# SSM tables on another engine, and the direct products behind the first projections

**Profile.** How to read it: one execution, slowest core, us unless ns; L and a number is a source line. 1 busy time by engine, 2 the same in 40 slices (tenths; PEclk the granted TensorE clock), 3 DMA queues, 4 the chain that set the end, 5 groups by cost and what they waited for, 6 DMA issues and landing times.

```text
span 2297.9 us, 28359 instructions
## 1 busy us (share of the span) xinstructions
PE 1970.1 (86%) x12062; PEld 1112.9 (48%) x12062; DVE 606.9 (26%) x1313; ACT 368.4 (16%) x787; POOL 356.9 (16%) x280
## 2 busy tenths in 40 slices
PE   4999969988898754999969888888849989998898
PEld 4567444434443224445634333333317767765775
DVE  2144341111111114212532111111125132035852
ACT  2133220000000002012321000000011130041131
POOL 0024330000000102012521000000012042040120
PEclk8999979999999986999979999999978999999899
DMA  9348139999999966322747999999964423417221
GB/s 368 108 161 298 73 111 415 426 424 424 425 426 425 426 263 226 91 83 91 277 151 292 425 425 421 425 423 421 424 252 149 155 76 127 162 48 214 74 85 55
DMA packets 139084, 594.36 MB, mean 259 GB/s; under 512 B 19332, under 2 KB 30612, under 8 KB 105024
## 3 DMA queue, kind: packets, MB, share of 16 engines
q1 hardware_dynamic: 113168, 557.86, 61.0%
q10 hardware_dynamic: 19600, 28.07, 3.6%
q0 software_dynamic: 6176, 6.42, 0.8%
HBM read 582.71 MB, written 21.65 MB: 263 GB/s over the span
## 4 chain that ended last, share of the span: by engine, by line
PE 80%; issue 8%; DVE 5%; ACT 3%; POOL 2%; DMA 2%; POOLq 0%; SPq 0%; ACTq 0%; DVEq 0%
PE banks L1215 20%; PE banks L1240 10%; PE banks L2026 7%; PE banks L1192 5%; PE banks L1609 4%; PE banks L2028 4%; PE banks L946 4%; PE banks L563 3%; PE banks L1611 2%; PE banks L2226 2%; PE banks L2423 2%; PE banks L324 2%; PE banks L694 2%; PE banks L722 2%; PE banks L341 1%
## 5 line engine op out<-in xcount | busy, mean ns | idle before, releaser
L1215 PE MATMUL banks<-RG,HT 128*64 128x512 f32 x2112 | 481.5, 609 | 89.0 <-issue 87.5
L1215 PEld LDWEIGHTS banks<-RG,HT 128*64 128x64 f32 x2112 | 172.4, 140 | 385.9 <-issue 383.7
L1344 POOL DMA_INDIRECT y_rows<-AR x66 | 64.4, 976 | 905.4 <-DVE AR L1244 892.4
L1224 DVE TENSOR_TENSOR AR<-AR,banks 128x256 f32<-128x256 f32 x66 | 39.7, 602 | 555.6 <-ACT AR L1220 496.7
L2026 PE MATMUL banks<-HT,RG 128*128 128x256 f32 x768 | 170.1, 383 | 0.7 <-ACT HT L443 0.7
L2026 PEld LDWEIGHTS banks<-HT,RG 128*128 128x128 f32 x768 | 146.9, 192 | 23.4 <-issue 2.4
L1192 PE MATMUL banks<-AR 128*128 128x256 bf16 x1152 | 149.9, 279 | 3.4 <-DVE AR L1181 3.4
L1220 ACT ACTIVATE AR<-banks 128x256 f32<-128x256 f32 x66 | 25.3, 383 | 786.6 <-PE banks L1215 786.6
L1192 PEld LDWEIGHTS banks<-AR 128*128 128x128 bf16 x1152 | 110.2, 100 | 62.9 <-issue 49.0
L1240 PE MATMUL banks<-RG,AR 128*64 128x512 f32 x528 | 120.6, 598 | 2.6 <-DVE AR L1233 2.6
L1240 PE MATMUL banks<-AR 128*64 128x512 f32 x528 | 120.6, 598 | 2.6 <-DVE AR L1233 2.6
(11 more groups left out here) (365 smaller groups left out, 2325.0 us busy)
## 6 DMA issues: line engine op xcount, KB each, us to landing
RG<-in_moe_w SPq DMA_DIRECT2D x165, 2048.0 KB, 19.9
AR<-in_moe_w SPq DMA_DIRECT2D x33, 2048.0 KB, 21.9
RG<-in_ada_w SPq DMA_DIRECT2D x24, 2048.0 KB, 8.5
RG<-in_attn_w_in SPq DMA_DIRECT2D x20, 2048.0 KB, 7.8
RG<-in_odd_w_in SPq DMA_DIRECT2D x6, 2048.0 KB, 16.8
RG<-in_ssm_w_in SPq DMA_DIRECT2D x4, 2048.0 KB, 9.5
AR<-y_rows ACTq DMA_DIRECT2D x6, 1024.0 KB, 8.8
RG<-in_even_w_in SPq DMA_DIRECT2D x2, 2048.0 KB, 20.2
```

Of the source, the lines that this page charges most:

```text
L1215: m = pe.matmul(p[64 * h:64 * h + 64, :], x[:, k, :], w[:, :, k, 256 * h:256 * h + 256], start=k == 0, stop=k == 7)
L1344: g.indirect_dma_start(y, off, E.Y[b], None, bounds_check=2047, oob_is_err=False).then_inc(*event)
```

**Old kernel.**

- median of three runs: 2298.01 us (2297.4 to 2299.72)
- profiled execution, own time: 2299.72 us
- its span in the trace: 2297.9 us
- TensorE busy over the span: 1970.1 us (86%)
- VectorE, ScalarE, GpSimd busy: 606.9, 368.4, 356.9 us
- chain that ended last: TensorE, issue, VectorE: 80%, 8%, 5%
- 2084.68 on, 27.73 us of the chain: output projection of the attention (L2226)
- 2133.29 on, 30.34 us of the chain: first eight SSM projections (L2423)
- TensorE clock granted, 2100 to 2150, and 2150 to 2200: 0.83, 1.00
- load of the second half of the attention's output weight, 2 MB: issued 2065.36, landed 8.0 us later
- VectorE operation on 128x1024 f32, most of them: 1.22 to 1.23 us
- GpSimd operation on 128x256 f32, undisturbed: 0.72 us

**Task.**

```python
def second_block(x, ...):                      # layer 0: attention, layer 1: SSM
    h = dilated_attention_mixer(rms_norm(x, attn_pre_norm), attn_w_in, attn_w_out, rel_bias)
    x = x + rms_norm(h, attn_post_norm)
    h = s5_mixer(rms_norm(x, ssm_pre_norm), ssm_w_in, ..., ssm_w_glu, ssm_b_glu, ssm_w_out)
    x = x + rms_norm(h, ssm_post_norm)

def s5_mixer(h, ...):
    u, z = split(h @ w_in)                     # 1024 columns each
    y = s5_scan(u, ...)
    g = gelu(y)
    return (g * sigmoid(g @ w_glu + b_glu) * silu(z)) @ w_out

def s5_scan(u, a_re, a_im, log_dt, b_re, b_im, c_re, c_im, d_skip):
    a_bar = exp(A * dt)                        # complex, per group and state
    b_bar = ((a_bar - 1) / A)[..., None] * Bm
    bu = einsum('bsgc,gpc->bsgp', u, b_bar)
    states = associative_scan(s[t] = a_bar * s[t-1] + bu[t])
    return einsum('bsgp,gcp->bsgc', states, Cm).real + d_skip * u
```

**Change tried.** Five things move. The inputs go from VectorE, ahead of the loop, to GpSimd, behind the gate. The direct products go behind the first eight SSM projections, write to banks 6 and 7, and are issued as four products of 32 columns where there were one of 32 and one of 96. The first step of the outputs (dve_outputs_begin) goes out of the attention's second half to the start of dve_attended, and the outputs of power 3 to the SSM's part of VectorE's program, where dve_direct now waits for the inputs first. The SSM projections use banks 0 to 3. And SyncE issues the power rows ahead of the second half of the output weight (key ("wo", 2, 1)) instead of behind it.

```diff
@@ -53,12 +53,12 @@
     "act_tables": ("dt", "radius", "sine", "cosine"),
     "act_projected": ("even_out", "odd_out", "qk_out", "pool_out"),
     "act_second": ("gate_out", "post_squares", "power_rows_out", "b_turned_out", "ssm_in_out", "gelu", "glu_out"),
-    "dve_tables": ("decay", "sine_in", "cosine_in", "powers", "angles", "outputs", "inputs", "readout"),
+    "dve_tables": ("decay", "sine_in", "cosine_in", "powers", "angles", "outputs", "readout"),
     "dve_routed": ("rows_zero", "group_logits", "expert_logits", "loads_counted", "ranked", "places", "addressed"),
     "dve_dist": ("dist_row_out", "dist_out"),
     "dve_states": ("rotated", "scanned", "turned_back"),
     "dve_post": ("post_sum", "post_out"),
-    "pool_second": ("gated_out", "joined", "states"),
+    "pool_second": ("gated_out", "inputs", "joined", "states"),
 }.items() for kind in kinds}
 
 
@@ -2169,8 +2169,6 @@
                 if hh:
                     for n in range(DIL_EARLY, DIL_LATE):
                         dve_dil_part(v, hh, n)
-                        if n == 7:
-                            dve_outputs_begin(v)
                 dil_done(v, hh)
                 dve_pairs(v, A2[hh], dve_dil_between(v, hh))
 
@@ -2266,22 +2264,23 @@
                         src = bass.AP(APD.tensor, ((2 * m + x) * 32 + r) * 128, [[0, 32], [4 * 128, 8], [1, 128]])
                         sp.dma_start(be[2 - m][32 * r:32 * r + 32], src).then_inc(*dm("row_loads", m, x, r))
 
-        def dve_inputs(v):
+        def pool_inputs(g):
 
             t1, t2 = ar(20 * KK, 8, 128), ar(21 * KK, 8, 128)
-            v.wait_ge(*at("row_loads", 2, 1, 3))
+            g.wait_ge(*at("row_loads", 2, 1, 3))
+            g.wait_ge(*at("matrix_loads", 3))
             for i in (2, 1, 0):
-                v.tensor_tensor(t1, BRE, BER[i], MUL)
-                vstep(v, v.tensor_tensor(t2, BIM, BER[i], MUL))
-                vstep(v, v.tensor_tensor(BER[i], BIM, BEI[i], MUL))
-                vstep(v, v.tensor_tensor(BEI[i], BRE, BEI[i], MUL))
-                vstep(v, v.tensor_tensor(BER[i], t1, BER[i], SUB))
-                v.tensor_tensor(BEI[i], t2, BEI[i], ADD).then_inc(*ev("inputs", i))
-                v.wait_ge(*at("inputs", i))
+                gstep(g, g.tensor_tensor(t1, BRE, BER[i], MUL))
+                gstep(g, g.tensor_tensor(t2, BIM, BER[i], MUL))
+                gstep(g, g.tensor_tensor(BER[i], BIM, BEI[i], MUL))
+                gstep(g, g.tensor_tensor(BEI[i], BRE, BEI[i], MUL))
+                gstep(g, g.tensor_tensor(BER[i], t1, BER[i], SUB))
+                g.tensor_tensor(BEI[i], t2, BEI[i], ADD).then_inc(*ev("inputs", i))
+                g.wait_ge(*at("inputs", i))
 
         def dve_outputs_begin(v):
 
-            t1, t2 = ar(2 * KK, 32, 32), ar(3 * KK, 32, 32)
+            t1, t2 = ar(14 * KK, 32, 32), ar(15 * KK, 32, 32)
             v.wait_ge(*at("matrix_loads", 3))
             cr, ci = bc(CR, 2, 32), bc(CI, 2, 32)
             v.tensor_tensor(t1, C2R, ci, MUL)
@@ -2317,38 +2316,33 @@
                 act.activation(BTT[:, 2 * q:2 * q + 2, :], PS[4 + q].rearrange("p (a b) -> p a b", a=2),
                                ACT.Copy).then_inc(*ev("b_turned_out", q))
 
-        CE123 = [ar(i * KK, 3, 32, 32) for i in (6, 10)]
-
         def pe_direct(pe):
 
             pe.wait_ge(*at("outputs", 3))
             pe.wait_ge(*at("b_turned_out", 3))
-            pe.wait_ge(*at("post_out", 2, 0))
             for T in range(8):
-                q = PS[2 * (T // 4)][:, 128 * (T % 4):128 * (T % 4) + 128]
-                for x in range(2):
-                    for r in range(4):
-                        pe.matmul(q[32 * r:32 * r + 32, 0:32], BTT[:, T, 128 * x + 32 * r:128 * x + 32 * r + 32],
-                                  (C2R, C2N)[x][:, 4 * T + r, :], start=x == 0, stop=x == 1, skip_group_check=True)
-                    for r in range(4):
-                        n = pe.matmul(q[32 * r:32 * r + 32, 32:128], BTT[:, T, 128 * x + 32 * r:128 * x + 32 * r + 32],
-                                      CE123[x][:, :, 4 * T + r, :], start=x == 0, stop=x == 1, skip_group_check=True)
+                for x, c in enumerate((CER, CEN)):
+                    for m in range(4):
+                        for r in range(4):
+                            n = pe.matmul(PS[6 + T // 4][32 * r:32 * r + 32, 128 * (T % 4) + 32 * m:128 * (T % 4) + 32 * m + 32],
+                                          BTT[:, T, 128 * x + 32 * r:128 * x + 32 * r + 32], c[m][:, 4 * T + r, :],
+                                          start=x == 0, stop=x == 1, skip_group_check=True)
                 if T % 4 == 3:
                     n.then_inc(*ev("direct", T // 4))
 
         def dve_direct(v):
 
-            one = ar(18 * KK, 32)
+            one = ar(21 * KK, 32)
+            v.wait_ge(*at("inputs", 0))
             vstep(v, v.tensor_reduce(one, IDN[:].rearrange("p (b w) -> p w b", b=4), AX, ADD))
             for q in range(2):
                 v.wait_ge(*at("direct", q))
                 k = KK4[:, 4 * q:4 * q + 4]
-                vstep(v, v.tensor_copy(k, PS[2 * q].rearrange("p (a m w) -> p a m w", a=4, m=4)))
+                vstep(v, v.tensor_copy(k, PS[6 + q].rearrange("p (a m w) -> p a m w", a=4, m=4)))
                 for T in range(4 * q, 4 * q + 4):
                     ins = v.scalar_tensor_tensor(out=KK4[:, T, 0, :], in0=one, scalar=DS[:, T:T + 1], in1=KK4[:, T, 0, :],
                                                  op0=MUL, op1=ADD)
             ins.then_inc(*ev("readout"))
-            v.wait_ge(*at("readout"))
 
         def pe_attended(pe):
             for n in range(DIL_EARLY, 8):
@@ -2357,7 +2351,6 @@
             pe.wait_ge(*at("att_out", "dil1", 7))
             pe_turn_b(pe)
             pe_post(pe, 2, OT2, ("gated_out", 7))
-            pe_direct(pe)
             for t in range(2):
                 pe_turn(pe, "ssm", t, W2[t], False, None)
 
@@ -2376,7 +2369,8 @@
                 act_turn(act, "ssm", t)
 
         def dve_attended(v):
-            for m in (1, 2, 3):
+            dve_outputs_begin(v)
+            for m in (1, 2):
                 dve_outputs(v, m, 14)
             v.wait_ge(*at("gated_out", 7))
             for t in range(2):
@@ -2410,14 +2404,16 @@
         def pe_ssm_in(pe, n):
 
             ci, j = n // 4, n % 4
-            b = (1, 3, 4, 5)[j] if n < 8 else 6 + n % 2
+            b = j if n < 8 else 6 + n % 2
             w = where[("ssm", ci)][0]
             pe.wait_ge(*landed(("ssm", ci)))
             if n < 4:
                 pe.wait_ge(*at("post_out", 2, 1))
             elif n < 8:
                 pe.wait_ge(*at("ssm_in_out", n - 4))
-            elif n >= 10:
+            elif n < 10:
+                pe.wait_ge(*at("readout"))
+            else:
                 pe.wait_ge(*at("ssm_in_out", n - 2))
             for k in range(8):
                 m = pe.matmul(PS[b][:, 0:256], w[:, k, 128 * j:128 * j + 128], HT[:, k, 0:256], start=k == 0, stop=k == 7)
@@ -2487,6 +2483,8 @@
             y = PS[4 + T % 2]
             if T >= 2:
                 pe.wait_ge(*at("gelu", T - 2))
+            if T == 0:
+                pe.wait_ge(*at("readout"))
             for m in range(4):
                 for r in range(4):
                     pe.matmul(y[32 * r:32 * r + 32, 64 * m:256], KK4[32 * r:32 * r + 32, T, m, :],
@@ -2507,7 +2505,7 @@
             pe.wait_ge(*at("turned_out", "ssm", 1, 1))
             for n in range(8):
                 pe_ssm_in(pe, n)
-            pe.wait_ge(*at("readout"))
+            pe_direct(pe)
             pe.wait_ge(*at("inputs", 0))
             pe_enter(pe, 0)
             for T in range(8):
@@ -2549,9 +2547,9 @@
             act.wait_ge(*at("out_store", 1))
 
         def dve_ssm(v):
+            for m in (3, 4):
+                dve_outputs(v, m, 18)
             dve_direct(v)
-            dve_inputs(v)
-            dve_outputs(v, 4, 18)
             dve_turn_in(v, 0)
             for T in range(8):
                 if T + 1 < 8:
@@ -2623,6 +2621,7 @@
             pool_odd_experts(g)
             pool_dilated(g)
             pool_gate(g)
+            pool_inputs(g)
             pool_ssm(g)
 
         def sp_program(sp):
@@ -2643,7 +2642,7 @@
                 if i == narrow[0]:
                     sp_overflow(sp, E1)
                     sp.wait_ge(*at("z_load1", 1))
-                if key == ("ssm", 0):
+                if key == ("wo", 2, 1):
                     sp_power_rows(sp)
                 sp.dma_start(view, src).then_inc(*dm(f"ring{slot}", i))
                 before[slot] = ended
```

**Predicted.** The prediction took the kernel's end as a chain on TensorE and summed -7.3 + 5.5 + 3 + 3 + 3 = +7, or about 2306 us (+0.35%). Its range was 2299 to 2316 us.

**Outcome.** New time over old: 1.0144, so slower.

The changed kernel takes 2331.2 us, the kernel before 2297.7 us in the same comparison: ratio 1.0144, 95% interval 1.0127 to 1.0162, or 33 us. That is more than four times the forecast 8 us, and beyond its range.

A forecast was written before the change was run, and what follows sets the result against it.

The forecast's parts named there:

- The sign: Whole kernel: forecast slower, about 2306 us or +0.35%; chances slower 0.65, same 0.22, faster 0.13.
- the five terms of the forecast: Kernel total: -7.3 us at the products' old place, +5.5 their work, +3 idle, +3 weight stall, +3 held VectorE.
- GpSimd holding VectorE: Norm of tile 1: eighteen 128x1024 GpSimd operations run through it and hold VectorE's longer operations, 3 us on that chain.
- The late weight: Output projection: power rows issued first delay the output weight's second half past TensorE's need at 2091.85, 3 us stall.
- an issue near 2086: SyncE's queue: power rows may start at 2072.5, their issue before took 16.2 us; with less, the weight is issued near 2086.
- the landing: Output weight's second half: lands near 2094, by its 8.0 us of before.
- The direct products: TensorE, behind eight projections: 512 issued instructions for 256, 5.5 us (3.8 if columns set it, 7.6 if issue), plus 3 us idle.
- the idle: TensorE, after the moved direct products: an idle like the earlier 3.48 us may follow dense small products again, 3 us.
- What the move gave at its old place: TensorE, after the attention's output projection: without direct products and the idle there, 3.8 + 3.5 = 7.3 us less.

**Why the forecast of 2306 us was wrong.**

The sign was right and the mechanisms were named, but three of the five terms of the forecast were far too small, and one was missing. (The five terms add up to 7.2 us, so to 2305 us and not 2306.) The changed kernel lost 33 us (2331.2 us against 2297.7), and no single cause has most of it. In the traces GpSimd's operations holding up VectorE's cost 10.8 us, the largest part, and the weight that was loaded late 7.9 us. The direct products took 14.7 us at their new place, where 0.6 us had passed before, and the work behind them became 3.4 us longer; they left 7.6 us free at their old place, so they cost 9.9 us net. Some 4 us more lie in parts that differ between traces without a cause shown. In kernel times, which hold those differences too, putting the parts back one after the other gives 2331.2, then 2320.2 with the inputs on VectorE, 2308.3 with the rows behind the weight as well, 2301.7 with the direct products wide as well, and 2298.3 for the kernel before.

**GpSimd holding VectorE, the largest cause: forecast 3 us, measured 10.8 us with the weight late and 10.9 us with the weight in time.** Both are counted from the start of the output projection to the first SSM projection: 59.8 us fell to 49.0 us, and 51.9 us to 41.0 us, when the inputs went back to VectorE. The kernel times fell by 11.0 us and by 15.7 us (2324.0 to 2308.3); of the 15.7 us, 4.4 us are there before the output projection begins in the two traces, and are not the hold. The forecast took one pair of operations before, 1.63 us in place of 1.23 us beside a GpSimd operation of 0.91 us, and put 3 us on the norm of tile 1. That step failed: it did not count the operations that would be held, and it left out the norm of tile 0. The delay is a wait for the end of the other operation. Each GpSimd operation on 128x1024 takes 2.35 us, or 3.2 us with a long VectorE operation in between; there were eighteen with hardly a gap, and the norm is a row of VectorE operations one behind the other, nine of them with two SBUF inputs. Most of these waited anew: in tile 0 among others 1.77, 2.20, 2.02 and 3.45 us for operations of 0.16, 0.16, 1.22 and 1.28 us. VectorE's part of the norm grew from 8.6 to 17.8 us for tile 0 and from 7.8 to 13.1 us for tile 1. Of the first growth TensorE felt 5.0 us, in which it stood still for the end of that norm, as the projection of tile 1 covered the rest; the second lies on the path in full. With GpSimd idle the two were back to 8.6 and 7.8 us. The Trainium skill states this on the page SBUF — State Buffer, section "Who interferes with whom": a VectorE instruction with two SBUF inputs contends with a GpSimd instruction that reads SBUF, and the port pair that they share is an exclusive lock. The trace agrees, in the operation on one column that took 2.20 us and ended within 0.01 us of GpSimd's; it agrees too in the one that read PSUM and one SBUF tile and kept its 1.41 us.

**The late weight: forecast 3 us, measured 7.9 us with GpSimd busy (59.8 to 51.9 us over the same stretch) and 8.0 us with GpSimd idle (49.0 to 41.0 us).** The kernel times fell by 7.2 us (2331.2 to 2324.0) and 11.9 us (2320.2 to 2308.3); of the 11.9 us, 3.6 us are there before the output projection begins in the two traces. The step that the rows would push it to an issue near 2086 was right (2086.10), in part by luck: the rows' issue began at 2074.14 and not at 2072.5, and took 11.9 us and not the 13.5 us that the forecast left for it. From the forecast's own figures, a landing near 2094 for a need at 2091.85, the stall was 2.2 us; it was written as 3. The step that failed is the landing. It was taken from a load that had the DMA queues to itself, 8.0 us; behind the rows and beside the gain vectors and the first SSM weight it took 13.0 us. TensorE was idle for 5.7 us, and when it began again its clock was granted at 0.50 of full speed, and at 0.70 over the next 4 us, so the 16 products that waited took 8.7 us in place of 6.9 us.

**The direct products: forecast 5.5 us of work and 3 us of idle, measured 6.5 and 8.2 us.** The work was sized well. The step that failed is the idle, which was taken to come once, as before. It came three times: 256 instructions, 128 products and their weight loads, came every 3.47 us and were used in 1.9 us, and each idle ended 1.3 to 1.4 us after a packet of instructions had arrived. Splitting the products doubled their number from 256 to 512 at the same number of columns. With the split alone undone the stretch fell from 14.7 to 7.8 us and the kernel took 2321.5 us. The Trainium skill describes a refill in blocks of 256 instructions on the page Runtime: NRT & Kernel Launch, section "Instruction fetch mechanics", and the trace agrees with that size; the page also says that the refill is hidden behind the issue of instructions, and there the trace decides otherwise for products this small. The first idle was the longest, 5.14 us; a 2 MB weight was on its way throughout it, and whether that lengthened it was not tried.

**The missing term: the clock behind the idles.** The 64 entering products and the projection behind them took 9.1 us in place of 5.7 us, at 0.61 of full speed, after 8.2 us of idle in 14.7 us. Nothing in the forecast stood for it.

**What the move gave at its old place: forecast 7.3 us, measured 7.6 us.** With inputs and rows as before, the time from the output projection to the first SSM projection fell from 48.6 to 41.0 us. With the products wide this gain nearly paid for the move: 2301.7 us, 0.16% above the kernel before (0.07% to 0.25%).

The forecast added its terms as if they stood apart. Over the stretch to the first SSM projection they do add: 7.9 us for the rows put back alone and 10.8 us for the inputs alone, 18.8 us for both. In the kernel times the single steps give 7.2 + 11.0 = 18.2 us and both together 22.9 us; the 4.7 us between lie outside that stretch, and no run shows their cause. What does shift is the place of the hold: with only the rows put back, they reached GpSimd 14 us later, tile 0's norm cost TensorE 0.5 us in place of 5.0 us, and the norm of tile 1 was held for 18.1 us in place of 13.1 us.

**What to carry to other kernels.**

Before work goes to GpSimd, look at what VectorE does meanwhile: a chain of short operations with two SBUF inputs can pay the rest of a GpSimd operation at each of them, so the price goes by the count of such operations and the GpSimd operation's length, not by VectorE's busy time. Here nine of them paid 9.2 us in one norm and 5.2 us in the other, beside GpSimd operations of 2.35 us. A transfer put ahead of a weight in one queue can cost the weight its wait and its speed (here it landed 13.0 us after its issue in place of 8.0 us), and the engine that waits can give up clock as well. Count instructions as well as columns when a product is split: here 512 small products took 14.7 us where 256 with the same columns took 7.8 us, and 8.2 and 3.65 us of that were idle, with instructions still to come.

**What the runs showed of the hardware.**

A VectorE operation on 128x1 took up to 2.20 us beside GpSimd, against 0.16 us alone. TensorE's instructions arrived at 256 per 3.47 us in the middle of a dense stretch, 13.6 ns for each, and the idle recurred at every such block, in the changed kernel and in the run with the inputs and rows put back (there 1.81 us in place of 1.53 us). In the changed kernel an idle of this kind ended 1.3 to 1.4 us after a packet of 16384 bytes on the instruction queue had ended, in the kernel before 1.6 us after. Around the 5.7 us without work TensorE was granted half of its clock (0.50 from 2096 to 2100), and 0.70 over the 4 us behind.
